# Five last slices of the down matrices instead of four, fillers ahead of the last up strips, and a closing part without GpSimd, in a one-layer decoder kernel

**Profiler page.** How to read it: one execution, slowest core, us unless ns; L and a number is a source line. 1 busy time by engine, 2 the same in 40 slices (tenths; PEclk the granted TensorE clock), 3 DMA queues, 4 the chain that set the end, 5 groups by cost and what they waited for, 6 DMA issues and landing times.

```text
span 586.6 us, 6390 instructions
## 1 busy us (share of the span) xinstructions
PE 439.4 (75%) x2689; PEld 215.0 (37%) x2689; DVE 85.5 (15%) x243; ACT 74.7 (13%) x199; POOL 22.7 (4%) x43
## 2 busy tenths in 40 slices
PE   9999999998946865486448744875485686489992
PEld 8886544542412331133112311241124142145551
DVE  2005340630200110011001100100013020011116
ACT  4001142620101000000000000000000010021125
POOL 0108001000000000000000000000000000000000
PEclk9999999999977876888687878877886897599997
DMA  8998959779999999999999999999999999999931
GB/s 317 407 311 337 411 226 357 283 291 412 428 429 425 428 428 429 427 426 427 429 428 429 429 428 428 429 428 428 429 427 427 420 429 427 369 362 361 360 121 72
DMA packets 43225, 223.75 MB, mean 381 GB/s; under 512 B 4432, under 2 KB 21504, under 8 KB 32576
## 3 DMA queue, kind: packets, MB, share of 16 engines
q1 hardware_dynamic: 41472, 217.80, 91.4%
q0 software_dynamic: 1568, 5.52, 2.6%
q10 hardware_dynamic: 160, 0.07, 0.0%
HBM read 222.32 MB, written 1.06 MB: 381 GB/s over the span
## 4 chain that ended last, share of the span: by engine, by line
PE 51%; DMA 41%; DVE 2%; SPq 2%; issue 2%; ACT 2%; DVEq 0%; ACTq 0%
DMA ring<-in_w_up 19%; DMA ring<-in_w_down 13%; PE psum L1303 11%; DMA ring<-in_w_gate 9%; PE psum L1063 7%; PE psum L1283 5%; PE psum L1118 4%; PE psum L1477 4%; PE psum L1425 3%; PE psum L1444 3%; PE psum L1067 2%; PE psum L1256 2%; PE psum L1042 1%; PE psum L1211 1%; PE psum L1456 1%
## 5 line engine op out<-in xcount | busy, mean ns | idle before, releaser
L1303 PE MATMUL psum<-ring,bias_area 128*32 128x512 f32 x896 | 128.3, 729 | 94.2 <-DMA ring<-in_w_down 40.2
L1303 PEld LDWEIGHTS psum<-ring,bias_area 128*32 128x32 f32 x896 | 33.6, 129 | 169.8 <-issue 168.8
L1425 PE MATMUL psum<-ring,bias_area 128*32 128x512 f32 x256 | 35.9, 723 | 19.1 <-DMA ring<-in_w_up 15.2
L1063 PE MATMUL psum<-hT,ring 128*128 128x256 f32 x192 | 42.1, 380 | 0.0
L1256 PE MATMUL psum<-pool_area,h_sb 128*128 128x128 f32 x256 | 35.9, 299 | 7.5 <-issue 6.8
L1256 PEld LDWEIGHTS psum<-pool_area,h_sb 128*128 128x128 f32 x256 | 34.0, 212 | 19.9 <-issue 18.2
L1063 PEld LDWEIGHTS psum<-hT,ring 128*128 128x128 f32 x192 | 36.3, 190 | 5.4 <-issue 0.4
L1477 PE MATMUL psum<-ring,bias_area 128*128 128x512 f32 (+1 forms) x80 | 30.6, 519 | 2.2 <-ACT bias_area L576 2.2
L1118 PE MATMUL psum<-ring,hT 128*128 128x512 f32 x64 | 29.5, 599 | 0.0
L1383 PE MATMUL psum<-qk_area,pool_area 128*128 128x512 f32 x48 | 22.0, 602 | 5.4 <-DVE qk_area L930 5.4
L1425 PEld LDWEIGHTS psum<-ring,bias_area 128*32 128x32 f32 x256 | 9.7, 130 | 42.5 <-issue 42.5
(11 more groups left out here) (197 smaller groups left out, 333.4 us busy)
## 6 DMA issues: line engine op xcount, KB each, us to landing
ring<-in_w_down SPq DMA_DIRECT2D x32, 2048.0 KB, 16.8
ring<-in_w_gate SPq DMA_DIRECT2D x31, 2048.0 KB, 18.7
ring<-in_w_up SPq DMA_DIRECT2D x30, 2048.0 KB, 19.3
ring<-in_w_in SPq DMA_DIRECT2D x3, 2048.0 KB, 18.4
ring<-in_w_out SPq DMA_DIRECT2D x2, 2048.0 KB, 10.1
ring<-in_w_ple_gate SPq DMA_DIRECT2D x4, 1024.0 KB, 14.4
x_sb<-in_x SPq DMA_DIRECT2D x2, 512.0 KB, 4.3
ring<-in_w_in SPq DMA_DIRECT2D x1, 1024.0 KB, 9.0
```

Source lines behind the costliest of these rows:

```text
L1063: return pe.matmul(psum[:, chunk_bank[m], half:half + SEQ], w[c // 2][:, c % 2, P * m:P * m + P], hT[:, c, :], start=(c == 0 and m % 2 == ...
L1303: last = pe.matmul(psum[SLOTS * e:SLOTS * e + SLOTS, bank, :], lhsT[:, SLOTS * e:SLOTS * e + SLOTS], slots[e][:, lo:lo + 512], start=start ...
L1425: last = pe.matmul(psum[SLOTS * e:SLOTS * e + SLOTS, bank, :], xT[:, c, SLOTS * e:SLOTS * e + SLOTS], experts[e][:, 512 * c:512 * c + 512] ...
```

**Starting point.**

| what | value |
| --- | --- |
| time, median of 3 runs (lowest to highest) | 587.07 us (586.91 to 588.9) |
| the profiled execution's own time | 588.77 us |
| its span | 586.6 us |
| TensorE busy | 439.4 us, 75% |
| VectorE, ScalarE, GpSimd busy | 85.5, 74.7, 22.7 us |
| DMA, mean over the span | 381 GB/s |
| DMA, four slices of a fortieth from 498.6 us | 369 362 361 360 GB/s (427 just before) |
| share of the chain that ended last | TensorE 51%, DMA 41% |

**Reference program.**

```python
def hier_moe(h, w_r1, b_r1, w_r2, b_r2, w_gate, w_up, w_down):
    ...  # routing: gates (tokens, groups, experts), at most two not zero in a token
    for g in range(N_EXPERT_GROUPS):
        a = jnp.einsum('td,edf->tef', hf, w_gate[g])
        u = jnp.einsum('td,edf->tef', hf, w_up[g])
        hid = (jax.nn.silu(a.astype(jnp.float32)) * u.astype(jnp.float32)
               * gates[:, g, :, None])
        y = y + jnp.einsum('tef,efd->td', hid.astype(h.dtype), w_down[g]).astype(jnp.float32)
    return y.astype(h.dtype).reshape(B, S, D)

def reference(...):
    ...
        x = x + hier_moe(rms_norm(x, g_ffn[i]), w_r1[i], b_r1[i], w_r2[i], b_r2[i],
                         w_gate[i], w_up[i], w_down[i])
        gate = jax.nn.sigmoid(jnp.dot(rms_norm(x, g_ple[i]), w_ple_gate[i]).astype(jnp.float32))
        x = x + (jnp.dot(p[i], w_ple_proj[i]).astype(jnp.float32) * gate).astype(x.dtype)
    return rms_norm(x, g_final)
```

**Patch.** The last two down matrices and w_ple_gate come in five slices, three of 256 columns and two of 128. open_slice can do one of the two chunks of a slice, and the second chunk of piece 2 (of the last chunk alone in a narrow slice) goes behind turn_slice. Twelve fillers stand between the arrival of the third and the fourth unit of the last up matrices. In the closing part the multiplication by g_final that GpSimd did goes to VectorE, which also squares the last 256 columns; the order of ScalarE's work and of the output stores changes. At the start the second tile of x goes through ScalarE's queue, the identity through SyncE's, and there is one filler less. The diff, without most of its context:

```diff
@@ -76,7 +76,12 @@
-SLICES, SLICE = 4, 256
+SLICE_ENDS = (256, 512, 768, 896, 1024)
+SLICES = len(SLICE_ENDS)
+SLICE_AT = tuple(zip((0,) + SLICE_ENDS, SLICE_ENDS))
+
+
+CHUNKS_OF = tuple(tuple(range(lo // P, hi // P)) for lo, hi in SLICE_AT)
 LAST = [(kind, q, e) for q in range(QUADS_PER_STEP) for kind in ("gate", "up") for e in range(QUAD)]
@@ -186,7 +191,7 @@
         p_sb = h_sb[:, 0, 512:1024].rearrange("p (t n) -> p t n", t=TILES)
-        gateT = bias_area[:, :].rearrange("p (c t) -> p c t", c=8)
+        gateT = [bias_area[:, SEQ * c:SEQ * c + SEQ] if c != 6 else pool_area[:, 0:SEQ] for c in range(8)]
         mixT = hT
@@ -213,6 +218,7 @@
         summed, filler_ready = sem("summed"), sem("filler_ready")
+        last_squared = sem("last_squared_on_vector")
         bias_ps, bias_row_ready = map(sem, ("bias_ps", "bias_row_ready"))
@@ -246,7 +252,10 @@
         w_out = a["w_out"][0].rearrange("(i c p) n -> i p c n", i=W_OUT_UNITS, c=4)
-        w_ple_gate = a["w_ple_gate"][0].rearrange("(s p c) n -> s p (c n)", s=SLICES, c=2)
+        def w_ple_gate(s):
+            lo, hi = SLICE_AT[s]
+            return a["w_ple_gate"][0][lo:hi].rearrange("(p c) n -> p (c n)", p=P)
+
         w_ple = a["w_ple_proj"][0].rearrange("(c p) n -> p c n", p=P)
@@ -259,7 +268,7 @@
-        sliced_down = a["w_down"][0].rearrange("g (q e) (c p) (s n) -> (g q) s p (e c) n", e=QUAD, p=P, s=SLICES)
+        rows_of_down = a["w_down"][0].rearrange("g (q e) (c p) n -> (g q) p (e c) n", e=QUAD, p=P)
         x_dram = a["x"][0].rearrange("(t p) n -> t p n", p=P)
@@ -303,7 +312,8 @@
         def slice_of(v, t, s):
-            return v[:, t, SLICE * s:SLICE * s + SLICE]
+            lo, hi = SLICE_AT[s]
+            return v[:, t, lo:hi]
@@ -317,8 +327,8 @@
         def _(sp):
-            for t in range(TILES):
-                sp.dma_start(x_sb[:, t, :], x_dram[t]).then_inc(x_in[t], 16)
+            sp.dma_start(x_sb[:, 0, :], x_dram[0]).then_inc(x_in[0], 16)
+            sp.dma_start(ident, a["consts"][:, 0:P]).then_inc(ident_in, 16)
             sp.sem_inc(ring_free, RING)
@@ -345,8 +355,10 @@
                 sp.dma_start(gains[:, 1, :], a["g_ffn"][0].rearrange("(p c) -> p c", p=P)).then_inc(later_gains_in, 16)
-                sp.dma_start(gains[:, 2, :].rearrange("p (i c) -> p i c", c=2),
-                             a["g_ple"][0].rearrange("(i p c) -> p i c", i=4, c=2)).then_inc(later_gains_in, 16)
+                sp.dma_start(gains[:, 2, 0:6].rearrange("p (i c) -> p i c", c=2),
+                             a["g_ple"][0][0:768].rearrange("(i p c) -> p i c", i=3, c=2)).then_inc(later_gains_in, 16)
+                sp.dma_start(gains[:, 2, 6:8], a["g_ple"][0][768:].rearrange("(i p) -> p i", i=2)
+                             ).then_inc(later_gains_in, 16)
             sp.wait_ge(bias_in, 16)
@@ -398,19 +410,18 @@
                 if kind == "ple":
-                    sp.dma_start(unit(slot)[:, 0:2 * D], w_ple_gate[part]).then_inc(slot_in[slot], 16)
+                    sp.dma_start(unit(slot)[:, 0:D * len(CHUNKS_OF[part])], w_ple_gate(part)).then_inc(slot_in[slot], 16)
                 elif kind == "down":
-                    sp.dma_start(unit(slot).rearrange("p (r n) -> p r n", n=SLICE), sliced_down[quad, part]
-                                 ).then_inc(slot_in[slot], 16)
+                    lo, hi = SLICE_AT[part]
+                    sp.dma_start(unit(slot)[:, 0:16 * (hi - lo)].rearrange("p (r n) -> p r n", r=16),
+                                 rows_of_down[quad][:, :, lo:hi]).then_inc(slot_in[slot], 16)
                 else:
                                  ).then_inc(slot_in[slot], 16)
-            for t in range(TILES):
-                for half in range(2):
-
-                    sp.wait_ge(*((final_out_act, 1) if (t, half) == (1, 0) else (final_out, min(2 * t + half + 1, 3))))
-                    sp.dma_start(out_dram[t][:, 512 * half:512 * half + 512], half_of(h_sb, t, half)
-                                 ).then_inc(out_done, 16)
+            for t, half, ready, at in ((0, 0, final_out, 1), (1, 0, final_out_act, 1), (1, 1, final_out, 2),
+                                       (0, 1, final_out, 3)):
+                sp.wait_ge(ready, at)
+                sp.dma_start(out_dram[t][:, 512 * half:512 * half + 512], half_of(h_sb, t, half)).then_inc(out_done, 16)
             sp.wait_ge(out_done, 16 * 2 * TILES)
@@ -442,7 +453,7 @@
                     extra = int((which, t) == (3, 1))
-                    act.wait_ge(squared, squares(which, t) + 2 + extra)
+                    act.wait_ge(squared, squares(which, t) + 2)
                     act.wait_ge(based, max(c, 1) + extra)
@@ -461,7 +472,7 @@
-            act.dma_start(ident, a["consts"][:, 0:P]).then_inc(ident_in, 16)
+            act.dma_start(x_sb[:, 1, :], x_dram[1]).then_inc(x_in[1], 16)
             act.dma_start(gain_rows, a["g_mix"][0].rearrange("(c p) -> c p", c=8)).then_inc(gains_in, 16)
@@ -512,7 +523,7 @@
-            act.wait_ge(later_gains_in, 32)
+            act.wait_ge(later_gains_in, 48)
             for t in range(TILES):
@@ -571,14 +582,16 @@
                 act.wait_ge(slice_ps, 2 * s + 1)
-                act.copy(last_down[:, 0, SLICE * s:SLICE * s + SLICE], psum[:, 6, 0:SLICE]).then_inc(slice_act, 1)
+                lo, hi = SLICE_AT[s]
+                act.copy(last_down[:, 0, lo:hi], psum[:, 6, 0:hi - lo]).then_inc(slice_act, 1)
                 act.wait_ge(turned_ps, 8 + s + 1)
-                act.activation(gateT[:, 2 * s, :], psum[:, 5, 0:SEQ], ACT.Copy, scale=gains[:, 2, 2 * s:2 * s + 1]
+                c = CHUNKS_OF[s][0]
+                act.activation(gateT[c], psum[:, 5, 0:SEQ], ACT.Copy, scale=gains[:, 2, c:c + 1]
                                ).then_inc(turned_act, 1)
                     act.wait_ge(squared, 6 + TILES * s + t)
-                    act.activation(scratch[:, 0:SLICE], slice_of(x_sb, t, s), ACT.Square,
+                    act.activation(scratch[:, 0:hi - lo], slice_of(x_sb, t, s), ACT.Square,
                                    accum_out=row_max[:, s, t:t + 1]).then_inc(squared, 1)
@@ -598,14 +611,18 @@
             open_piece(0)
-            for n in range(1, len(PIECES)):
-                open_piece(n)
-                if n == len(PIECES) - 1:
-                    load_table(ACT.Sqrt)
-                square_piece(n - 1)
-            square_piece(len(PIECES) - 1)
-            for t in range(TILES):
-                root_of(3, t)
+            open_piece(1)
+            square_piece(0)
+            open_piece(2)
+            square_piece(1)
+            open_piece(3)
+            open_piece(4)
+            square_piece(2)
+            load_table(ACT.Sqrt)
+            root_of(3, 0)
+            square_piece(3)
+            act.wait_ge(last_squared, 1)
+            root_of(3, 1)
             act.wait_ge(gained, 1)
@@ -669,10 +686,6 @@
-            pool.wait_ge(gain_ready, 1)
-            pool.wait_ge(final_x, 3)
-            pool.tensor_tensor(half_of(h_sb, 1, 0), half_of(x_sb, 1, 0), g_final[:, 0:512], ALU.mult).then_inc(gained, 1)
-
@@ -803,7 +816,7 @@
             base_of(1, 0)
-            dve.wait_ge(later_gains_in, 32)
+            dve.wait_ge(later_gains_in, 48)
             for t in range(TILES):
@@ -976,14 +989,16 @@
                 dve.wait_ge(slice_ps, 2 * s + 2)
-                dve.tensor_copy(last_down[:, 1, SLICE * s:SLICE * s + SLICE], psum[:, 5, 0:SLICE]).then_inc(slice_vec, 1)
+                lo, hi = SLICE_AT[s]
+                dve.tensor_copy(last_down[:, 1, lo:hi], psum[:, 5, 0:hi - lo]).then_inc(slice_vec, 1)
                 dve.wait_ge(slice_added, s + 1)
-                x_slice = x_sb[:, :, SLICE * s:SLICE * s + SLICE]
-                dve.tensor_tensor(x_slice, x_slice, psum[:, 4, :].rearrange("p (t n) -> p t n", t=TILES), ALU.add
+                x_slice = x_sb[:, :, lo:hi]
+                dve.tensor_tensor(x_slice, x_slice, psum[:, 4, 0:TILES * (hi - lo)].rearrange("p (t n) -> p t n", t=TILES), ALU.add
                                   ).then_inc(x_sliced, 1)
-                dve.wait_ge(turned_ps, 8 + s + 1)
-                dve.tensor_scalar(gateT[:, 2 * s + 1, :], psum[:, 4, 0:SEQ], gains[:, 2, 2 * s + 1:2 * s + 2], None,
-                                  ALU.mult).then_inc(slice_turned, 1)
+                for c in CHUNKS_OF[s][1:]:
+                    dve.wait_ge(turned_ps, 8 + s + 1)
+                    dve.tensor_scalar(gateT[c], psum[:, 4, 0:SEQ], gains[:, 2, c:c + 1], None, ALU.mult
+                                      ).then_inc(slice_turned, 1)
             dve.wait_ge(squared, 6 + TILES * SLICES)
@@ -998,18 +1013,29 @@
                     base_of(3, 0)
+            dve.wait_ge(final_x, len(PIECES))
+            dve.tensor_tensor_reduce(h_sb[:, 1, 768:], x_sb[:, 1, 768:], x_sb[:, 1, 768:], 1.0, 0.0, ALU.mult, ALU.add,
+                                     sum_sq[:, 2:3]).then_inc(last_squared, 1)
```

(80 more changed lines are left out.)

**After the run.** The edit cost 0.58% of the run time.

The changed kernel takes 591.32 us (median of 7 runs, 589.84 to 592.03) against 587.91 us for the kernel before beside it (7 runs): a ratio of 1.0058, 95% interval 1.0046 to 1.0070, or 3.4 us slower. The prediction was 587.8 us, 584.8 to 590.8. The seven times of the changed kernel lie at 589.8 to 589.9 us (two) and at 591.2 to 592.0 us (five), and the profiled execution, at 592.03 us, is one of the upper ones. The profiled spans are 589.8 and 586.6 us, 3.2 us apart.

The account below looks back on a forecast made before the run. TensorE was taken to set the pace from the last up strips to the closing part. Sigmoid 1.9 us later, closing 0.8 less, start 0.4 less: +0.7 us, 587.8 us, range 584.8 to 590.8 at 8 in 10.

Parts of the forecast that it names:

- the closing part starts from the last turn: Closing part: ScalarE opens piece 0 at 572.04 while TensorE still has pieces to finish, so the last gate matmul does not start it.
- a cut slice moves gate matmuls ahead of it: Last slice cut in two: half of a slice's opens, 3.7 us, moves ahead of the last turn.
- The forecast of the cost: Cut last slice: 3.7 us of opens, 1.1 of narrow down matmuls, 0.3 of handoffs, less 0.4 for half-width squares.
- 1.3 us of the fillers: Last up strips: quick pace saves 3.0 us, 1.7 given back waiting for a second down slice, net 1.3.
- 1.5 us of the covered copies: After each turn: held-back half of piece 2 covers a 0.6 us copy, 2.2 us in all, 1.5 net of waits.
- a wait costs its length: Second down slices: 1.7 us of the fillers' gain given back in waits, with no term for slower work afterwards.
- the start would give up to 0.4 us with one filler less: Start of the kernel: one filler less makes it up to 0.4 us faster.
- the closing part gains 0.8 us: Closing part: VectorE's 1.37 us add falls to about 0.45 and the last two stores bunch less, 0.8 us less.
- narrow rows would not bind: Last down transfers: narrow rows slowing them was left out of the sum, named only as a way to 592 us.
- The 592 us that the prediction gave for slow narrow rows: Whole kernel: 592 us if narrow rows slow the transfers; slower had 0.19.

**Why the prediction was right in direction and too small by 2.7 us.**

The forecast was 0.7 us more, 587.8 us with a range up to 590.8; it became 3.4 us more (ratio 1.0058) and 591.32 us, just outside the range. A change within 0.5% had the best chance, 0.65; it became 0.58%, the side that had 0.19. The main cause is the fifth slice: with four slices of 256 columns and everything else as changed, the kernel took 587.62 us, a ratio of 0.9999, so that the cut of the last slice costs 3.5 us.

- **That the closing part starts from the last turn, and that a cut slice moves gate matmuls ahead of it: right.** The span from the third turn to the last grew from 14.28 to 17.61 us with no wait for a transfer in it. With the fourth slice's gate matmuls put behind the last turn, five slices, transfers and matmuls unchanged, the kernel took 588.33 us, a ratio of 1.0017: 2.4 of the 3.5 us are this order. The rest fits the 1.2 us by which the stretch was still longer than in the kernel before: by its chain 0.6 us of gate matmuls (8.14 against 7.50; the half piece held back from the second slice, 0.86 us, now stands in it), 0.3 of adds, 0.2 of down products and 0.1 of handoffs. The forecast of the cost was 4.7 us, too high by 1.2 against the 3.5 measured. In the trace its terms came out as 3.0 us of gate matmuls instead of 3.7, 0.2 of down products instead of 1.1 (the four narrow ones take 1.01, 1.01 and 1.89 for the last two), 0.1 of handoffs instead of 0.3, and 0.2 back from the last turn to the sigmoid (3.39 against 3.60 us) instead of 0.4. That error made the forecast larger; what made it too small are the gains set against it.

- **That 1.3 us of the fillers and 1.5 us of the covered copies would remain on the path and pay most of that: the step that failed.** The fillers did what was said in the up strips (9.97 to 7.08 us). But the down matrices do not come sooner for it: the second one of the second slice was taken at 532.05 to 532.90 us in six kernels that waited for it, with and without fillers, and at 533.88 us in the profiled run of the changed kernel, which also waited. Without the fillers TensorE still waited 0.44 us for it, and the changed kernel took 590.09 us, a ratio of 1.0044, not more. Alone in the kernel before they bring 0.8 us (0.9987). The fillers and the cover (the half piece held back behind each turn, which hides the copy there) buy the same slack in front of that matrix, which the kernel before takes at 533.78 us: 0.9 to 1.7 us, to be spent once. The forecast counted 2.8 us. And behind that matrix the cover had nothing to gain: with the start put back and four slices TensorE waited for the second matrices of the second, third and fourth slice (1.91, 0.87 and 0.55 us), which came 14.2 to 14.6 us apart, while the kernel before spends 14.3 us on a slice. So the 0.6 us saved at each turn went into the next wait. With four slices and the rest as changed the last turn came only 0.5 us earlier than before. Fillers, cover and closing part together brought 1.0 us (0.9983) where the forecast had 3.6, and the closing part alone accounts for about 1.0 by the traces. The cover was not run by itself.

- **That a wait costs its length: incomplete.** After the 2.00 us wait the profiled run of the changed kernel shows a granted clock of 0.85 and then 0.58, and down products, gate matmuls and add of 2.49, 2.08 and 2.08 us instead of 1.93, 1.13 and 1.89: 1.7 us more. A term for it was missing. Half of it was taken up again: with the start put back, and without the fillers, TensorE waited 0.77 and 0.80 us for the third slice's second matrix, and the changed kernel did not. From the slow products' start to the end of the last turn it took 39.12 us, those two 38.31 and 38.34, so 0.8 us of it reached the end. It is there in some runs only, so how much of the median it makes stays open.

- **That the start would give up to 0.4 us with one filler less: wrong in sign.** The identity, now second on SyncE's queue, landed at 6.03 us, 0.8 us after the last filler. The first projection began at 10.22 instead of 8.83 us. With the start put back the kernel took 589.38 us, a ratio of 1.0030, 1.6 us less; in the kernel with four slices the same edit was worth 0.9 us. Other profiled runs of the new start began the projection at 8.68 to 8.89 us and of the old one at 8.23 to 8.38, so about 0.5 us is regular. In the profiled run of the changed kernel the sixteen transposes behind the identity took 3.43 us (421 ns each by the median) against 1.90 us (273 ns) in three others with the same start, with no wait between them and a granted clock of 1.00 in both; what slowed them is not shown. The delay is still there at 533 us: the changed kernel took the second slice's second matrix 1.45 us after the run without fillers, whose projection had begun 1.50 us sooner. How often it happens, and so what the rest of the 0.9 to 1.6 us is, stays open.

- **That the closing part gains 0.8 us: right, a little low.** From the first sigmoid (572.04 and 576.30 us) to the end of the span it takes 13.5 us instead of 14.56, 1.06 us less; VectorE's slow add of 1.37 us is 0.42 us now. The same stretch takes 13.5 us in all six profiled kernels with the new closing part and 14.5 in the kernel before with fillers alone. It was read from the traces and not run by itself.

- **That narrow rows would not bind: right, though they are slower.** Rows of 1 KB came at 348 GB/s (550 to 557 us of the kernel before) and those of 512 bytes at 304 GB/s (558 to 565 us of the changed one), yet TensorE never waited in the two narrow slices. (Both stretches also hold longer rows of w_ple_gate, and no run changed the row length by itself.) The 592 us that the prediction gave for slow narrow rows is near the measured time, but not for that reason. The Trainium skill's page "DMA: Bandwidth & Descriptors", section "Specifications", gives 512 B as the least transfer for line rate. The trace differs: whole units of one long row a partition came at 428 GB/s.

The account along one path of runs: fillers, held-back halves and closing part together 1.0 us less than before (0.9983), the new start on top 0.9 us more (0.9999), the fifth slice on top 3.5 us more (1.0058). Set against the forecast, the gains were counted 2.6 us too high (3.6 for 1.0), the start was 1.3 us off (0.9 more instead of 0.4 less), and the fifth slice was counted 1.2 us too dear: 2.6 + 1.3 - 1.2 = 2.7 us.

**What to carry to other kernels.**

Before a last piece is cut smaller, look at what starts the next stage: here it was the last turn, not the last matmul, so work that used to stand behind that point moved ahead of it, and only its order had to change to get most of the loss back. Two edits that both bring an engine earlier to the same transfer share one slack; find when that transfer lands, and count the slack once. Where transfers come at the pace at which an engine already works, time saved on the engine turns into waits. A small early transfer that everything waits for should not stand second in its queue to save a filler: here it began the first projection about 0.5 us later.

**What the runs showed of the hardware that was not expected.**

- The clock after a wait of about 2 us went either way. It fell after waits of 2.00 us (products 2.49 us) and 1.88 us (3.22 us, granted clock 0.51), and stayed at 1.00 after 1.82, 1.83 and 1.91 us. The length of the wait alone does not decide. The Trainium skill's page "TensorE: Matmul & The Clock Gate", section "What's actually happening", says that at its start one and the same kernel meets the lower clock for a number of matmuls that varies from run to run. These runs fit that for a wait in mid-kernel: the five kernels run the same instructions in the slice ahead of it.
- A down product of half the width is not half the time, but near it: 1.01 us for 128 columns against 1.86 us for 256, less than the 1.2 us that I had forecast, and 1.89 us for two of them back to back.
